# A final RMSNorm moved from a stage of its own into the last two experts of a mixture-of-experts stage

### What does this kernel compute?

```python
D_MODEL = 1024
SEQ = 128
DEC_SEQ = 2048
N_EXPERTS = 16
D_EXPERT = 1024
EC_FACTOR = 2
NORM_EPS = 1e-6

def _rmsnorm(x, g):
    xf = x.astype(jnp.float32)
    y = xf * lax.rsqrt(jnp.mean(xf * xf, axis=-1, keepdims=True) + NORM_EPS)
    return (y * g.astype(jnp.float32)).astype(x.dtype)

def _expert_choice_ffn(h, p):
    B, N, D = h.shape
    cap = EC_FACTOR * N // N_EXPERTS
    probs = jax.nn.softmax((h @ p['w_router']).astype(jnp.float32), axis=-1)
    gates, idx = lax.top_k(jnp.swapaxes(probs, 1, 2), cap)
    xsel = jax.vmap(lambda hb, ib: hb[ib])(h, idx)
    hid = jax.nn.silu(jnp.einsum('becd,edf->becf', xsel, p['w_gate'])) * jnp.einsum('becd,edf->becf', xsel, p['w_up'])
    yo = jnp.einsum('becf,efd->becd', hid, p['w_down']) * gates[..., None].astype(h.dtype)
    return jax.vmap(lambda ib, yb: jnp.zeros((N, D), yb.dtype).at[ib.reshape(-1)].add(yb.reshape(-1, D)))(idx, yo)

def _layer(x, cvec, p, states, grid):
    mods = (jax.nn.silu(cvec) @ p['w_ada'] + p['b_ada'])[..., None, :]
    sh1, sc1, g1, sh2, sc2, g2 = jnp.split(mods, 6, axis=-1)
    h = _rmsnorm(x, p['norm1_g']) * (1 + sc1) + sh1
    o, new_states = _mixers(h, p, states, grid)
    x = x + g1 * o
    h = _rmsnorm(x, p['norm2_g']) * (1 + sc2) + sh2
    x = x + g2 * _expert_choice_ffn(h, p)
    return x, new_states

def reference(...):
    ...
    xp, st = _layer(xp, c_ctx, params[l], zero, False)
    ...
    y_prompt = _rmsnorm(xp, final_norm_g)
    ...
    xs, _ = _layer(xs, c, params[l], (state_lru[:, l], state_rwkv[:, l], state_gla[:, l]), True)
    y_sample = _rmsnorm(xs, final_norm_g)
    return (y_prompt, y_sample, new_state_lru, new_state_rwkv, new_state_gla)
```

### What was edited?

`stage_final` is gone; its work is done inside the stage of the experts. With E1 = expert 14 and E2 = expert 15:

- The 17 tiles of `y`, with the sums of experts 0 to 13 in them, are loaded into nine buffers during E1 and E2, squared by ScalarE, normed by VectorE in place and stored to the outputs. The loads and stores are issued by SyncE between the loads of the weight parts; a load into a buffer that has been used first waits until its store has landed.
- The roots are taken in four batches, from statistics that all tiles share in one buffer.
- The scatter of expert 14 into `y` waits until all 17 tiles are loaded. Expert 15 is no longer scattered into `y`.
- The rows which experts 14 and 15 picked are gathered from `y` once the scatter of 14 has landed (expert 15's into `xs`, expert 14's into two of the raw weight buffers). To expert 15's rows its own result `yo` is added on VectorE. Both sets are normed and scattered over the rows of the outputs: when all tiles are stored, first those of 14, and when these have landed, those of 15.

```diff
--- before.py
+++ after.py
@@ -3087,7 +3087,7 @@
                                 in_offset=bass.IndirectOffsetOnAxis(ap=parts.rows[0:P, b, e:e + 1], axis=0)).then_inc(parts.sel_in[e % 2], 16)
 
 
-def stage_experts(nc, parts, h2, y, mods, picked):
+def stage_experts(nc, parts, h2, y, mods, picked, final_g, y_prompt, y_sample):
 
 
 
@@ -3103,6 +3103,10 @@
     ident, rows_all, ctx_gates, sel, raw, w = parts.ident, parts.rows, parts.gates, parts.sel, parts.raw, parts.w
     raw_in, hi_done, lo_done, used, sel_in = parts.raw_in, parts.hi_done, parts.lo_done, parts.used, parts.sel_in
     assert KD == KE
+    TILES, HELD, FIRST = T // P, 9, 8
+    E1, E2 = N_EXP - 2, N_EXP - 1
+    LATE1, LATE2 = TILES, TILES + len(blocks)
+    BATCHES = ((0, FIRST), (FIRST, TILES), (LATE1, LATE2), (LATE2, LATE2 + len(blocks)))
     with Stage(nc, "moe") as st:
         res_row = st.sb("res", [P, 2, D])
         xs, yo = st.sb("xs", [P, 3, D]), st.sb("yo", [P, 3, D])
@@ -3116,13 +3120,35 @@
             "gate_mm", "up_mm", "silu_done", "prod_done", "hid_hi", "hid_lo"))
         x_hi, x_lo, down_mm, yt_done, back_mm, scaled = (st.sem2(n) for n in (
             "x_hi", "x_lo", "down_mm", "yt_done", "back_mm", "scaled"))
+        f_row, f_x, f_sq = st.sb("f_row", [P, D]), [st.sb(f"f_x{u}", [P, D]) for u in range(HELD)], st.sb("f_sq", [P, D])
+        f_stat = st.sb("f_stat", [P, 4, BATCHES[-1][1]])
+        out_rowf, out_rows = st.sb("out_rowf", [P, 2, 2]), st.sb("out_rows", [P, 2, 2], U32)
+        f_in, f_stored = ([st.sem(f"{n}{u}") for u in range(HELD)] for n in ("f_in", "f_stored"))
+        f_row_in, f_cleared, f_squared, f_mean, f_root, f_rstd, f_normed, f_added = (st.sem(n) for n in (
+            "f_row_in", "f_cleared", "f_squared", "f_mean", "f_root", "f_rstd", "f_normed", "f_added"))
+        out_indexed, late1_in, late2_in, late1_out, late2_out = (st.sem(n) for n in (
+            "out_indexed", "late1_in", "late2_in", "late1_out", "late2_out"))
+
+        def held(b):
+            return (TILES - 1 - b) // HELD + 1
+
+        def late(which, b):
+
+            n = blocks[b][1]
+            if which:
+                return xs[0:n, b, :]
+            return raw[b // 2][0:n, :, :].rearrange("p k c -> p (k c)")[:, b % 2 * D:(b % 2 + 1) * D]
+
+        def is_expert(e, which):
+            return isinstance(e, int) and e == which
 
         def experts(eng, body):
 
             body(0, True)
-            with eng.Fori(1, N_EXP - 1) as e:
+            with eng.Fori(1, E1) as e:
                 body(e, True)
-            body(N_EXP - 1, False)
+            body(E1, True)
+            body(E2, False)
 
         with st.block() as block:
             @block.sync
@@ -3136,7 +3162,35 @@
                             continue
                         sp.wait_ge(lo_done[(k - RAW) % RING], part_count(e, k - RAW, RING))
                         sp.dma_start(raw[k % RAW][:, :, :], part_source(e, k)).then_inc(raw_in[k % RAW], 16)
+                        if k == 0 and is_expert(e, E1):
+                            sp.dma_start(f_row[:, :], final_g.unsqueeze(0).to_broadcast([P, D])).then_inc(f_row_in, 16)
+                        if is_expert(e, E1):
+                            for t in {8: (0, 1), 9: (2, 3), 10: (4, 5), 11: (6, 7)}.get(k, ()):
+                                load_tile(t)
+                        if is_expert(e, E2):
+                            for t in {0: (8,), 7: (9, 10), 8: (11, 12), 9: (13,), 10: (14, 15), 11: (16,)}.get(k, ()):
+                                if t >= HELD:
+                                    store_tile(t - HELD)
+                                load_tile(t)
+
+                def load_tile(t):
+                    u = t % HELD
+                    if t == 0:
+                        sp.wait_ge(scattered, 48 * E1)
+                    if t >= HELD:
+                        sp.wait_ge(f_stored[u], 16)
+                    sp.dma_start(f_x[u][:, :], y[t * P:(t + 1) * P, :]).then_inc(f_in[u], 16)
+
+                def store_tile(t):
+                    u = t % HELD
+                    sp.wait_ge(f_normed, t + 1)
+                    dst = y_prompt[0] if t == 0 else y_sample[0, (t - 1) * P:t * P, :]
+                    sp.dma_start(dst, f_x[u][:, :]).then_inc(f_stored[u], 16)
                 experts(sp, body)
+                for t in range(TILES - HELD, TILES):
+                    store_tile(t)
+                for u in range(HELD):
+                    sp.wait_ge(f_stored[u], 16 * held(u))
 
             @block.gpsimd
             def _(pool):
@@ -3162,12 +3216,40 @@
                         pick(pool, parts, picked, e + 2)
                     if e:
                         pool.wait_ge(scattered, 48 * e)
+                    if e == E2:
+                        break
                     for u in range(2):
                         pool.wait_ge(scaled[u], KD // 2 * (e + 1))
+                    if e == E1:
+                        for u in range(HELD):
+                            pool.wait_ge(f_in[u], 16 * held(u))
                     for b, (s0, n) in enumerate(blocks):
                         pool.indirect_dma_start(out=y, out_offset=bass.IndirectOffsetOnAxis(ap=row(e, b, n), axis=0),
                                                 in_=yo[0:n, b, :], in_offset=None, compute_op=ALU.add).then_inc(scattered, 16)
-                pool.wait_ge(scattered, 48 * N_EXP)
+
+                def gather_late(which, sem):
+                    for b, (s0, n) in enumerate(blocks):
+                        pool.indirect_dma_start(out=late(which, b), out_offset=None, in_=y,
+                                                in_offset=bass.IndirectOffsetOnAxis(ap=row(E1 + which, b, n), axis=0)).then_inc(sem, 16)
+
+                def scatter_late(which, sem):
+                    for b, (s0, n) in enumerate(blocks):
+                        pool.wait_ge(f_normed, (LATE1, LATE2)[which] + b + 1)
+                        dst, at = (y_prompt[0], rows_all[0:n, b, E1 + which:E1 + which + 1]) if b == 2 else (y_sample[0], out_rows[0:n, which, b:b + 1])
+                        pool.indirect_dma_start(out=dst, out_offset=bass.IndirectOffsetOnAxis(ap=at, axis=0),
+                                                in_=late(which, b), in_offset=None).then_inc(sem, 16)
+                pool.wait_ge(turned, KD * N_EXP)
+                gather_late(1, late2_in)
+                for k in (9, 10):
+                    pool.wait_ge(lo_done[k % RING], part_count(E2, k, RING))
+                gather_late(0, late1_in)
+                pool.wait_ge(out_indexed, 3)
+                for u in range(HELD):
+                    pool.wait_ge(f_stored[u], 16 * held(u))
+                scatter_late(0, late1_out)
+                pool.wait_ge(late1_out, 48)
+                scatter_late(1, late2_out)
+                pool.wait_ge(late2_out, 48)
 
             @block.tensor
             def _(pe):
@@ -3255,6 +3337,55 @@
                     act.wait_ge(turned, KD * e + k + 1)
                     act.copy(xT[0][:, k, :], ps_g[k % 2][:, 0:N_SLOT]).then_inc(x_hi[k % 2], 1)
 
+                def square(t):
+                    u = t % HELD
+                    act.wait_ge(f_in[u], 16 * (t // HELD + 1))
+                    if t:
+                        act.wait_ge(f_squared, t)
+                    act.activation(f_sq[:, :], f_x[u][:, :], ACT.Square, accum_out=f_stat[:, 0, t:t + 1]).then_inc(f_squared, 1)
+
+                def square_late(which, b):
+                    n, at = blocks[b][1], (LATE1, LATE2)[which] + b
+                    act.wait_ge(f_squared, at)
+                    if which:
+                        act.wait_ge(f_added, len(blocks) + b + 1)
+                    else:
+                        act.wait_ge(late1_in, 48)
+                    act.activation(f_sq[0:n, :], late(which, b), ACT.Square, accum_out=f_stat[0:n, 0, at:at + 1]).then_inc(f_squared, 1)
+
+                def roots(x):
+                    lo, hi = BATCHES[x]
+                    act.wait_ge(f_mean, x + 1)
+                    act.activation(f_stat[:, 2, lo:hi], f_stat[:, 1, lo:hi], ACT.Sqrt).then_inc(f_root, 1)
+
+                def finish_gated(e, q):
+
+                    if is_expert(e, E1) and q == 2:
+                        act.wait_ge(f_cleared, 1)
+                    if is_expert(e, E1) and q >= 2:
+                        for t in range(4 * (q - 2), 4 * (q - 1)):
+                            square(t)
+                    if is_expert(e, E2) and q >= 2:
+                        for t in range(FIRST + 4 * (q - 2), FIRST + 4 * (q - 1)):
+                            square(t)
+
+                def finish_down(e, i):
+
+                    if is_expert(e, E1) and i == 0:
+                        roots(0)
+                    if is_expert(e, E2):
+                        if i == 0:
+                            square(TILES - 1)
+                        elif i == 1:
+                            roots(1)
+                        elif i == 5:
```

(101 more changed lines are left out.)

### What does the profiler show before the change?

How to read it: one execution, slowest core, us unless ns; L and a number is a source line. 1 busy time by engine, 2 the same in 40 slices (tenths; PEclk the granted TensorE clock), 3 DMA queues, 4 the chain that set the end, 5 groups by cost and what they waited for, 6 DMA issues and landing times. The chain is left out here.

```text
span 3573.4 us, 91755 instructions
## 1 busy us (share of the span) xinstructions
PE 3180.9 (89%) x37513; PEld 2903.7 (81%) x37513; DVE 2275.4 (64%) x4492; ACT 1614.5 (45%) x2913; POOL 842.9 (24%) x1189
## 2 busy tenths in 40 slices
PE   7899989999599999999959871899999999999991
PEld 4887867677489989999957760899999999999991
DVE  4575549995377777777767758455555555555553
ACT  2313666665344444444445640344444444444442
POOL 0100000000256556566522200111211111111000
PEclk8999999999799999999979985899999999999996
DMA  5455436665634454444366622556665555666646
GB/s 179 129 176 163 93 88 214 196 210 150 180 89 107 115 140 99 93 103 101 69 162 187 184 92 90 190 181 191 205 192 186 186 187 189 186 205 190 189 142 218
DMA packets 582464, 558.04 MB, mean 156 GB/s; under 512 B 211406, under 2 KB 527118, under 8 KB 581178
## 3 DMA queue, kind: packets, MB, share of 16 engines
q1 hardware_dynamic: 551980, 465.10, 43.9%
q0 software_dynamic: 30160, 88.35, 8.9%
HBM read 416.10 MB, written 137.22 MB: 155 GB/s over the span
## 5 line engine op out<-in xcount | busy, mean ns | idle before, releaser
L3297 DVE TENSOR_TENSOR exp_wlo<-exp_raw,exp_whi 128x2048 fp32r<-128x2048 f32 x192 | 440.0, 2293 | 361.2 <-ACT exp_whi L3252 353.6
L3252 ACT CAST exp_whi<-exp_raw 128x2048 fp32r<-128x2048 f32 x189 | 359.8, 1904 | 73.5 <-DMA exp_raw<-in_w_up 73.5
L1030 PE MATMUL mix_acc<-proj_hThi,mix_wlo 128*128 128x448 f32 (+3 forms) x920 | 357.6, 389 | 14.6 <-DVE mix_wlo L1398 14.6
L1030 PE MATMUL mix_acc<-proj_hTlo,mix_whi 128*128 128x448 f32 (+3 forms) x920 | 335.2, 364 | 0.0
L1030 PE MATMUL mix_acc<-proj_hThi,mix_whi 128*128 128x448 f32 (+3 forms) x920 | 334.8, 364 | 0.0
L3181 PE MATMUL moe_o<-moe_hidhi,exp_wlo 128*128 128x272 f32 x1024 | 306.1, 299 | 0.0
L3181 PE MATMUL moe_g<-moe_xThi,exp_wlo 128*128 128x272 f32 x1024 | 300.2, 293 | 1.0 <-DVE moe_xTlo L3301 1.0
L3168 POOL DMA_INDIRECT y<-moe_yo,exp_sel x32 | 51.3, 1604 | 1052.5 <-DVE moe_yo L3311 983.2
L3181 PE MATMUL moe_g<-moe_xThi,exp_whi 128*128 128x272 f32 x1024 | 297.4, 290 | 0.0
L3181 PE MATMUL moe_u<-moe_xThi,exp_wlo 128*128 128x272 f32 x1024 | 296.7, 290 | 0.0
L3181 PE MATMUL moe_o<-moe_hidhi,exp_whi 128*128 128x272 f32 x1024 | 296.5, 290 | 0.0
(11 more groups left out here) (373 smaller groups left out, 8565.6 us busy)
## 6 DMA issues: line engine op xcount, KB each, us to landing
exp_raw<-in_w_gate SPq DMA_DIRECT2D x64, 1024.0 KB, 5.2
exp_raw<-in_w_up SPq DMA_DIRECT2D x64, 1024.0 KB, 5.2
exp_raw<-in_w_down SPq DMA_DIRECT2D x64, 1024.0 KB, 5.4
scn_plain<-rec SPq DMA_DIRECT2D x68, 384.0 KB, 3.7
rec<-mix_arena SPq DMA_DIRECT2D x24, 896.0 KB, 4.3
proj<-mix_out POOLq DMA_DIRECT2D x88, 224.0 KB, 2.6
scn_grc<-grec SPq DMA_DIRECT2D x136, 128.0 KB, 3.9
mix_arena<-in_w_ada SPq DMA_DIRECT2D x12, 1024.0 KB, 6.0
```

The source lines that it names most:

```text
L1030: mm = pe.matmul(acc[n % ACCS][0:width, 0:tn], wt[:, k, 0:width], hT[hp][:, k, t0:t0 + tn], start=k == 0 and i == 0, stop=k == KD - 1 and ...
L3252: act.copy(w[k % RING][0][:, :, :], raw[k % RAW][:, :, :]).then_inc(hi_done[k % RING], 1)
L3297: dve.tensor_tensor(w[k % RING][1][:, :, :], raw[k % RAW][:, :, :], w[k % RING][0][:, :, :], ALU.subtract).then_inc(lo_done[k % RING], 1)
```

### How fast was the old version?

| | |
|---|---|
| median of 3 executions | 3571.68 us (3569.35 to 3578.96) |
| span of the profiled execution | 3573.4 us |
| TensorE busy, matmul / weight load | 3180.9 us (89%) / 2903.7 us (81%) |
| VectorE / ScalarE / GpSimd busy | 2275.4 us (64%) / 1614.5 us (45%) / 842.9 us (24%) |

### Faster or slower?

Run time stayed within half a per cent, down by 0.4%.

The changed kernel takes 3556.31 us (median of 4, 3554.47 to 3557.55), beside 3573.86 us for the kernel before in the same comparison: 0.996 of the time, with an interval of 0.9948 to 0.9973, or 17.5 us by the medians. The forecast was 3537 us, about 35 us off. The direction held; the gain was half of that by the medians, and 0.4% against a forecast of some 1.0% by the ratio.

What follows compares the result with a forecast made beforehand. TensorE was taken to bound the kernel up to 3501 us, with a serial end of 70.8 us behind it. 47 us off the end less about 14 gave 33 us off, 3538 us; predicted 3537 us, range 3520 to 3558 us.

Steps and rivals of the forecast that it cites:

- That the end shrinks by 47 us: After the last scaling: additions, norms and scatters of experts 14 and 15 take about 24 us where 70.8 were.
- That store landings hold the weight parts back: In expert 15 SyncE waits eight times for a store to land, with the last four weight parts behind in its queue.
- That the parts come 4, 7 and 13 us late and TensorE loses as much: Expert 15: two store-and-part pairs take about 10 us against 6 us between parts; parts 9, 10, 11 late, TensorE stalls equally.
- That the waits could chain up past 47 us: Rival, chance 0.02 for slower: waits chain through loads, squares, late scatter and gathers in the last expert, ending about 3585 us.
- That the late scatter of expert 14 adds 2 us: Expert 14's scatter waits for tile 16, holding up expert 15's first scaling and both late gathers by perhaps 2 us more.
- That VectorE and ScalarE have room: During the experts, VectorE and ScalarE have room for 17 norms and squares; no loss was put down for it.

### Why the gain was half of the forecast

**The main cause.** The final norm's second stage, 70.8 us from the last scaling to the end, was replaced by 19.5 us. In return the last expert grew by 32.4 us, because nine buffers can't hold 17 tiles: eight times a tile must be stored, the store must land, and the next tile be loaded into its buffer (a pair of transfers), and SyncE waited out each landing with the last four weight parts of the last expert behind it in its queue. With the 16 transfers left out the last expert was 25.7 us shorter and the kernel took 3537.9 us (0.9898 of the time before, against 0.996 for the changed kernel). With all of them made, but issued by the idle GpSimd and with the stores up to three tiles ahead of the loads, it took 3536.6 us (0.9902).

**That the end shrinks by 47 us.** Right, and a little small: 51.2 us. The end was forecast at 24 us and took 19.5 us. Before the last scaling's end lie most of the additions, and the rest of them, the roots and the first set's norms took 5.0 us where 8 were forecast. The three scatters of a set were priced at the 1.56 us of the accumulating ones. The chain that ended last in the changed kernel shows what the plain ones take:

```profile
3538.09 0.98 POOL out_y_sample L3239
3539.07 0.30 issue
3539.38 2.82 DMA out_y_prompt<-exp_raw,exp_rows_all
```

They took some 1 us each to issue, and the first of them went out while the norms were still running. So the first set had landed 4.3 us after the norms, where 7.7 were forecast. The second set took 10.2 us to the end of the span, more than its 7.7, and 6.5 of them lie behind its last issue, where the forecast had 3 us of landing.

**That store landings hold the weight parts back.** The mechanism was right: eight waits, 50.0 us of SyncE's time, and part 11 out 27 us later behind part 7 than before. With the same pairs issued by GpSimd, still one after the other, the four parts went out in 17.96 us again and ScalarE's waits of 8.22 and 8.96 us for a part were gone. The Trainium skill, "DMA: Bandwidth & Descriptors", section "Anatomy of one DMA — SWDGE (gpsimd) path", says that a DMA engine never waits on a semaphore and that any such wait is served by the issuing sequencer before it dispatches; the trace agrees, with part 11 late by 27 us at SyncE's issue, while a part took 7.1 us to land against 5.5 before. The same page, section "Issuing engines are not separate DMA queues", says that issuing from several engines saves only the time to initiate, which is usually small, since all run on the same 16 DMA engines. By that rule the move to GpSimd would have brought little; what it took away was no issue time but a wait in front of the parts, and the last expert fell from 100.7 to 91.9 us.

**That the parts come 4, 7 and 13 us late and TensorE loses as much.** This is the term that was mis-sized: about 14 us were forecast for all stalls, and 34.4 us came, 32.4 in the last expert and 2.0 in the one before. Part 8 was in time, as forecast (ScalarE waited 0.42 us for it), and two gaps of 9.13 and 9.66 us at the next parts make 18.8 us. Three errors are in the term. First, two pairs were put at about 10 us, which is less than two stores at the 5.6 us they were priced at. A store that goes out right behind a 1 MB part went out 7.7 to 7.9 us ahead of the reload that waited for it (6.7 the first time), and one behind a reload 5.3 to 5.4, so that a group of two pairs took 13.3 to 14.5 us from part to part. Second, TensorE's loss was put equal to the lateness of the last part. ScalarE and VectorE work in order, so the 8.22 us wait for part 9, four squares behind it and 1.49 us for part 10 also held the halves of the hidden values for the first product of the down phase, and the 8.96 us wait for part 11, again with four squares behind it, held the copy of the first result. TensorE stood for 9.13 and 9.66 us at work that needed neither part 9 nor part 11. Third, nothing was put down for TensorE's clock: behind the gaps the granted clock fell (0.73 in the mean over the rest of the last expert), and the products of the last expert kept it busy for 73.50 us and not 67.18, 6.3 us more.

**That the waits could chain up past 47 us.** This was the rival. The chain through squares that hold ScalarE, late scatter and late gathers was there, but it and everything else came to 34.4 us, and the kernel stayed faster.

**That the late scatter of expert 14 adds 2 us.** The path was right and the size too small: in the changed kernel VectorE waited 11.14 us for the scatter and ScalarE 8.30 us for the gather behind it, and TensorE had three gaps of 0.98, 3.49 and 1.59 us from it, 6.1 us in all. With the scatter freed of the reloads and the pairs left in SyncE's queue these three gaps were gone, but the parts came later still, the gaps at them grew by 8.7 us, and the last expert took 102.6 us and the kernel 0.9968 of the time before. So that run shows no gain, and not that the late scatter was free. With the parts on time and the pairs still one after the other, the end of the chain of pairs is what counts: the last expert then took 91.9 us, with VectorE waiting 20.36 us for the scatter and ScalarE 7.9 us for two tiles to square. It took 76.7 us when the pairs were overlapped. So the two losses lie in part side by side and not end to end. Moving the pairs off SyncE's queue alone gave 8.9 us of the last expert, freeing the scatter alone nothing that could be measured, and both 24.0 us.

**That VectorE and ScalarE have room.** Wrong by some us. With no pairs to wait for, the last expert was still 6.7 us longer than before the change. ScalarE's squares stood ahead of a copy that TensorE waited for, 2.29 us there and 2.0 us in expert 14, the additions of 2.7 us went in between the last two scalings, and TensorE was busy 1.7 us longer, with the granted clock below 1.00 behind that gap (0.98 in the mean over the last expert).

### What carries over to other kernels?

A wait in a queue is paid by everything behind it: before a store-then-reload pair is put between prefetches, set the time that the store takes to land, measured behind the transfer it will follow, against the spacing of the prefetches, and give pairs that must wait to an engine that is idle. Then ask which operations stand behind a late operand on an in-order engine, not which one reads it. And when two delays come from one chain, remove each alone and both together (here 8.9, nothing and 24.0 us), and look whether taking one away has moved the other.

### What was not expected of the hardware?

TensorE's granted clock fell with the gaps, and the matmuls that followed were slower than before it. Windows of the changed kernel (the first ends with the start of the first gap and has 1.00, which is 2.4 GHz; the others' means lie between that and the level of 1.2 GHz, which is 0.50):

```profile
3460.00:3475.00 15.00, 14.51 (x116) 14.29 (x114) 4.72 (x5) 5.79 (x9) 0.00 (x0) 1.00 0.69 226
3475.00:3484.00 9.00, 0.35 (x1) 0.35 (x2) 3.79 (x5) 4.27 (x7) 0.00 (x0) 0.67 0.73 237
3484.00:3490.00 6.00, 5.76 (x30) 5.54 (x29) 0.00 (x0) 0.00 (x0) 0.00 (x0) 0.64 0.58 186
...
3500.00:3510.00 10.00, 9.02 (x54) 8.79 (x52) 1.72 (x8) 2.54 (x7) 4.14 (x4) 0.73 0.68 114
```

116 instructions in 14.51 us are 125 ns each; behind the first gap 30 took 5.76 us, 192 ns each, and behind the second 54 took 9.02 us, 167 ns each. That is 2.0 and 2.3 us more on top of the gaps themselves, so a stall of 9 us costs about 11, an estimate that takes the instructions of the three windows to be alike. Over the whole of the last expert, with the same products before and after, TensorE was busy 6.3 us longer than before the change.
